# Loads of the head by channel halves, and transposes of five norm tiles by DMA, in a decoder block on 8 cores

## The edit

- The head loads x in two pairs around the small vectors; the first w_ada block now waits for the second 128 tokens of x; w_ada comes in the order 2, 0, 3, 1 (scale and shift of channels 0 to 511, then of 512 to 1023), with the first channel halves of the two Q/K blocks of w_in between.
- Scale and shift are made in two halves. Channels 512 to 1023 of tile 0 go unscaled from PSUM into `hT` on ScalarE, and VectorE scales them in place (TM). Q products may start on the first half of the channels, seven of them held open in PSUM, and tile 0 is transposed before the A tasks.
- Tiles 2 and 3 of the first norm and 1 to 3 of the second are transposed by DMA from `xn`/`xn2` into `hT`/`h2T`, four transfers (256 KB each) a tile, issued by SyncE; scale and shift are then applied in place.
- LOOK, AGE, QFIRST and LATE2, which steer the order, have new values.

```diff
--- before.py
+++ after.py
...
 FSTEPS = [(0, 0), (1, 0), (2, 0), (3, 0)] + [(q, t) for q in (3, 0, 1, 2) for t in (1, 2, 3)]
 HALVES = ("Q", "V", "C", "F1", "F2")
-ADA_HEAD = (0, 1, 2, 3)
+ADA_HEAD = (2, 0, 3, 1)
 ADA_MID = (6, 7, 8, 9, 4, 5, 11, 10)
 GATE = (4, 5, 10, 11)
+TURN1 = (2, 3)
+TURN2 = (1, 2, 3)
 
 
 def on_act(task):
 
     k = task[0]
     if k == "T":
-        return task[1] == 0 and task[2] % 2 == 0
+        return task[1] == 0 and (task[2] > 3 or task[2] % 2 == 0)
...
-    return task[0] == "Q" and task[1] == 0 and task[2] < 4
+    return task[0] == "Q" and task[1] == 0 and task[2] < 7
...
-    norm = lambda t: [("T", t, kc) for kc in range(8)]
+    norm = lambda t: [("T", t, kc) for kc in range(8)] if t not in TURN1 else []
...
-    norm2 = lambda t: [("N", t, kc) for kc in range(8)]
+    norm2 = lambda t: [("N", t, kc) for kc in range(8)] if t not in TURN2 else []
...
-    q = [("A", ci) for ci in ADA_HEAD] + norm(0)
-    q += [("Q", 0, m, h) for h in range(2) for m in range(4)] + [("Q", 0, m, h) for m in range(4, 8) for h in range(2)]
+    q = norm(0) + [("A", ci) for ci in ADA_HEAD]
+    q += [("Q", 0, m, h) for h in range(2) for m in range(7)] + [("Q", 0, 7, h) for h in range(2)]
...
-LATE2 = 0
-QFIRST = 2.0
+LATE2 = None
+QFIRST = 1
...
-AGE_A, AGE_D, AGE_S = 1.0, 0.0, 10.0
-LOOK = 80
+AGE_A, AGE_D, AGE_S = 3, 2, 6
+LOOK = 35
...
-            if x[0] in slow and e == "D":
+            if x[0] in slow and e == "D" and (x[0] != "XN" or x[1] != 1):
...
-    links = 6.0
+    links = 4.0
...
+        for b in range(2):
+            sp.dma_start(out=xs[0][b], in_=x_d[b * 128:(b + 1) * 128, :]).then_inc(ld_xs[0][b], 16)
         sp.dma_start(out=vecs[:], in_=vecs_d).then_inc(ld_vecs, 16)
+        for b in range(2, 4):
+            sp.dma_start(out=xs[0][b], in_=x_d[b * 128:(b + 1) * 128, :]).then_inc(ld_xs[0][b], 16)
         sp.dma_start(out=cbf[:], in_=cbf_d).then_inc(ld_cbf, 16)
-        for b in range(4):
-            sp.dma_start(out=xs[0][b], in_=x_d[b * 128:(b + 1) * 128, :]).then_inc(ld_xs[0][b], 16)
         for t in (2, 3):
             for b in range(4):
                 tb = 4 * t + b
                 sp.wait_ge(v_ev, VEV[("XN", 2, b)] if t == 3 else max(VEV[("XN", t1, b1)] for t1 in range(2) for b1 in range(4)))
                 sp.dma_start(out=xs[t][b], in_=x_d[tb * 128:(tb + 1) * 128, :]).then_inc(ld_xs[t][b], 16)
-        sp.wait_ge(p_fill, FILL[("T", 3, 7)])
+        for t in TURN1:
+            sp.wait_ge(p_fill, last_of(("Q", "V", "C"), (t - 2,)))
+            for b in range(4):
+                sp.wait_ge(v_ev, VEV[("XN", t, b)])
+                sp.dma_start(out=hT[t % 2][:, :, b * 128:(b + 1) * 128], in_=xn[:, b, :], transpose=True).then_inc(ld_turn1[t][b], 16)
+        if 3 in TURN1:
+            for b in range(4):
+                sp.wait_ge(ld_turn1[3][b], 16)
+        else:
+            sp.wait_ge(p_fill, FILL[("T", 3, 7)])
...
+        for t in TURN2:
+            sp.wait_ge(p_o, NU)
+            for b in range(4):
+                sp.wait_ge(v_ev, VEV[("NN", t, b)])
+                sp.dma_start(out=h2T[t][:, :, b * 128:(b + 1) * 128], in_=xn2[t][:, b, :], transpose=True).then_inc(ld_turn2[t][b], 16)
...
+        def win_half(f, h, landed):
+            pool.dma_start(out=flat(win[f])[:, 2048 * h:2048 * h + 2048], in_=win_d[f * 128:(f + 1) * 128, 2048 * h:2048 * h + 2048]).then_inc(landed, 16)
...
-            if ci == 1:
+            if ci == ADA_HEAD[0]:
                 pool.wait_ge(ld_xs[0][1], 16)
             pool.dma_start(out=flat(wa_head[ci]), in_=ada_src(ci)).then_inc(ld_wah[ci], 16)
-        for h, landed in ((0, ld_win[3]), (1, ld_win3b)):
-            pool.dma_start(out=flat(win[3])[:, 2048 * h:2048 * h + 2048], in_=win_d[3 * 128:4 * 128, 2048 * h:2048 * h + 2048]).then_inc(landed, 16)
-        for f in (4, 5):
-            win_load(f)
+            if ci == ADA_HEAD[1]:
+                for f in (3, 4):
+                    win_half(f, 0, ld_win[f])
+        for f in (3, 4):
+            win_half(f, 1, ld_winb[f])
+        win_load(5)
...
-        def h_ready(t):
-            pe.wait_ge(v_ev, max(VEV[("T", t, kc)] for kc in range(8) if not on_act(("T", t, kc))))
-            if t == 0:
-                pe.wait_ge(a_ev, max(AEV[("T", 0, kc)] for kc in range(0, 8, 2)))
+        def h_ready(t, hs=(0, 1)):
+            if t:
+                pe.wait_ge(v_ev, max(VEV[("TM" if t in TURN1 else "T", t, kc)] for h in hs for kc in range(4 * h, 4 * h + 4)))
+            else:
+                if 0 in hs:
+                    pe.wait_ge(v_ev, max(VEV[("T", 0, kc)] for kc in (1, 3)))
+                    pe.wait_ge(a_ev, max(AEV[("T", 0, kc)] for kc in (0, 2)))
+                if 1 in hs:
+                    pe.wait_ge(v_ev, max(VEV[("TM", 0, kc)] for kc in range(4, 8)))
...
-                    h_ready(t)
+                    h_ready(t, (0,))
                     if t == 0:
                         pe.wait_ge(ld_win[f], 16)
-                elif t == 0 and f == 3:
-                    pe.wait_ge(ld_win3b, 16)
+                else:
+                    h_ready(t, (1,))
+                    if t == 0:
+                        pe.wait_ge(ld_winb[f], 16)
...
-                act.wait_ge(v_mod1, 2)
                 act.wait_ge(p_fill, FILL[task])
-                act.activation(out=hT[0][:, kc, :], in_=bank_bf(BANK[task]), func=AF.Identity, scale=sm(SM_A1 + kc), bias=sm(SM_S1 + kc)).then_inc(a_ev, 1)
+                if kc > 3:
+                    act.activation(out=hT[0][:, kc, :], in_=bank_bf(BANK[task]), func=AF.Identity).then_inc(a_ev, 1)
+                else:
+                    act.wait_ge(v_mod1, 2)
+                    act.activation(out=hT[0][:, kc, :], in_=bank_bf(BANK[task]), func=AF.Identity, scale=sm(SM_A1 + kc), bias=sm(SM_S1 + kc)).then_inc(a_ev, 1)
...
+            if k == "TM":
+                t, kc = task[1:]
+                if t:
+                    for b in range(4):
+                        dve.wait_ge(ld_turn1[t][b], 16)
+                else:
+                    dve.wait_ge(a_ev, AEV[("T", 0, kc)])
+                dve.tensor_scalar(out=hT[t % 2][:, kc, :], in0=hT[t % 2][:, kc, :], scalar1=sm(SM_A1 + kc), scalar2=sm(SM_S1 + kc), op0=ALU.mult, op1=ALU.add).then_inc(v_ev, 1)
...
-                if ci == 3:
-                    dve.wait_ge(v_ev, max(VEV[("A", c)] for c in ADA_HEAD))
-                    dve.scalar_tensor_tensor(out=sm(SM_A1, 8), in0=sm(SM_MODT + 8, 8), scalar=1.0, in1=vecs[:, V_G1:V_G1 + 8], op0=ALU.add, op1=ALU.mult).then_inc(v_mod1, 1)
-                    dve.tensor_copy(sm(SM_S1, 8), sm(SM_MODT, 8)).then_inc(v_mod1, 1)
-                    dve.wait_ge(v_mod1, 2)
+                if ci < 2:
+                    o = 4 * ci
+                    dve.wait_ge(v_ev, max(VEV[("A", ci)], VEV[("A", ci + 2)]))
+                    dve.scalar_tensor_tensor(out=sm(SM_A1 + o, 4), in0=sm(SM_MODT + 8 + o, 4), scalar=1.0, in1=vecs[:, V_G1 + o:V_G1 + o + 4], op0=ALU.add, op1=ALU.mult).then_inc(v_mod1, 1)
+                    dve.tensor_copy(sm(SM_S1 + o, 4), sm(SM_MODT + o, 4)).then_inc(v_mod1, 1)
+                    dve.wait_ge(v_mod1, 2 * ci + 2)
...
-                dve.wait_ge(p_fill, FILL[task])
+                if t in TURN2:
+                    for b in range(4):
+                        dve.wait_ge(ld_turn2[t][b], 16)
+                else:
+                    dve.wait_ge(p_fill, FILL[task])
                 dve.wait_ge(v_ev, VEV[("AF",)])
                 if t == 0:
                     dve.wait_ge(p_fill, last_of(("Q", "V", "C"), (3,)))
-                dve.tensor_scalar(out=h2T[t][:, kc, :], in0=bank_bf(BANK[task]), scalar1=sm(SM_A2 + kc), scalar2=sm(SM_S2 + kc), op0=ALU.mult, op1=ALU.add).then_inc(v_ev, 1)
+                dve.tensor_scalar(out=h2T[t][:, kc, :], in0=h2T[t][:, kc, :] if t in TURN2 else bank_bf(BANK[task]), scalar1=sm(SM_A2 + kc), scalar2=sm(SM_S2 + kc), op0=ALU.mult, op1=ALU.add).then_inc(v_ev, 1)
```

More of the change, by code:

```diff
@@ L151, in took @@
             return {"AU": 0.065, "AL": 0.107, "AR": 0.05}[k] + 0.836e-3 * 2 * (512 - qlo_of(t[1]))
+        if k == "N" and t[1] in TURN2:
+            return 0.5
         return {"X": 0.97, "XR": 0.49, "T": 0.68, "Q": 0.5, "QB": 0.575, "QE": 0.535, "RS": 0.5, "NS": 0.97, "NR": 0.5, "N": 0.68, "F1": 0.5}[k]
+    if k == "N" and t[1] in TURN2:
+        return 0.25
     if k == "VA":
@@ L167, in took @@
     if k == "A":
-        return 0.61 if t[1] in GATE else (0.5 if t[1] == 3 else 0.09)
-    return {"X": 1.14, "XN": 0.665, "T": 0.455, "QB": 0.665, "V": 0.6, "SC": 0.08, "SA": 0.08, "AF": 0.3, "W": 1.2, "O": 0.67, "NS": 1.15, "NN": 0.67,
+        return 0.61 if t[1] in GATE else (0.4 if t[1] < 2 else 0.09)
+    return {"X": 1.14, "XN": 0.665, "T": 0.455, "TM": 0.25, "QB": 0.665, "V": 0.6, "SC": 0.08, "SA": 0.08, "AF": 0.3, "W": 1.2, "O": 0.67, "NS": 1.15, "NN": 0.67,
             "N": 0.455, "F2": 1.41}[k]
@@ L251, in plan @@
             w = tile_ops(t - 2, Q) if t >= 2 else []
```

(82 more changed lines are left out.)

## The program it belongs to

```python
h = modulate(rms_norm(x, norm1_g), shift1, scale1)      # x (2048, 1024) per core
b_gate, c_gate, u, q, k, v = split(h @ w_in)            # 6 x 512 columns
y_conv = b_gate * causal_depthwise_conv(c_gate * u, conv_w)
q, k = rms_norm per head of 64                          # 8 heads
# stick-breaking attention, per block of 128 queries:
z = q @ k.T * scale;  log_beta = log_sigmoid(z)
rc = reverse cumsum of where(causal, log_beta - z, 0);  log_rem = rc moved by one
a = where(causal, exp(log_beta + log_rem), 0);  y_attn = a @ v
mix = concat(rms_norm(y_conv), rms_norm(y_attn))
x = x + gate1 * (mix @ w_out)
h2 = modulate(rms_norm(x, norm2_g), shift2, scale2)
x = x + gate2 * (square(relu(h2 @ w_ff1)) @ w_ff2)      # 4096 inner columns
# shift, scale, gate (twice) = silu(c) @ w_ada + b_ada
```

## Where the time went without the edit

| | before |
|---|---|
| median of 3 runs | 1000.77 us (1000.01 to 1001.67) |
| the profiled execution | 1002.4 us, span of its slowest core 1000.8 us |
| spans of the 8 cores | 997.1 to 1000.8 us |
| TensorE (PE) busy | 938.3 us, 94% |
| VectorE (DVE) busy | 689.5 us, 69% |
| ScalarE (ACT) busy | 553.7 us, 55% |
| mean granted TensorE clock, by core | 0.984 to 0.996 |

### One profiled run, no edit

How to read it: one execution, slowest core, us unless ns; L and a number is a source line. 1 busy time by engine, 2 the same in 40 slices (tenths; PEclk the granted TensorE clock), 3 DMA queues, 4 the chain that set the end, 5 groups by cost and what they waited for, 6 DMA issues and landing times.

```text
span 1000.8 us, 18523 instructions; the slowest of 8 cores (997.1 to 1000.8 us)
## 1 busy us (share of the span) xinstructions
PE 938.3 (94%) x5152; PEld 413.3 (41%) x5152; DVE 689.5 (69%) x1045; ACT 553.7 (55%) x763; POOL 28.5 (3%) x55
## 2 busy tenths in 40 slices
PE   0389999999999989999999999999999999999998
PEld 0234444444434434343434344444444444444443
DVE  1156967867756888987877787967646666665557
ACT  3167889999898878989888931442231111111110
POOL 3000000000000000000000000000000000000000
PEclk9989999999999999999999999999999999999999
DMA  8998202100622251244454567045054041300013
GB/s 166 159 210 191 85 2 53 33 1 1 149 60 69 90 148 38 44 85 84 82 87 71 91 166 244 22 77 93 1 85 77 9 84 22 64 1 1 22 79 153
DMA packets 15502, 80.07 MB, mean 80 GB/s; under 512 B 1712, under 2 KB 1840, under 8 KB 9648
## 3 DMA queue, kind: packets, MB, share of 16 engines
q0 software_dynamic: 7344, 50.33, 29.1%
q1 hardware_dynamic: 8064, 28.56, 8.0%
HBM read 118.73 MB, written 8.39 MB: 127 GB/s over the span
## 4 chain that ended last, share of the span: by engine, by line
PE 88%; DMA 4%; DVE 3%; issue 3%; ACT 2%; DVEq 0%; SPq 0%; POOL 0%; ACTq 0%; POOLq 0%
PE ps L1061 22%; PE ps L1049 22%; PE ps L984 8%; PE ps L1078 6%; PE ps L1028 5%; PE ps L954 5%; PE ps L1072 5%; PE ps L1109 4%; PE ps L1092 4%; PE ps L971 3%; DMA arena<-w_ada 2%; DMA arena<-x 1%; PE ps L1113 1%; PE ps L940 1%; PE ps L1014 1%
## 5 line engine op out<-in xcount | busy, mean ns | idle before, releaser
L1061 PE MATMUL ps<-arena 128*128 128x512 bf16 x1024 | 228.3, 379 | 1.5 <-DVE arena L1392 1.5
L1049 PE MATMUL ps<-arena 128*128 128x512 bf16 x1024 | 228.6, 379 | 0.2 <-issue 0.2
L1419 DVE TENSOR_TENSOR arena<-arena 128x1024 bf16<-128x1024 f32 (+3 forms) x160 | 169.6, 1060 | 61.3 <-ACT arena L1231 59.6
L1204 ACT ACTIVATE arena<-ps 128x512 f32<-128x512 f32 x96 | 57.2, 597 | 242.0 <-PE ps L1049 240.3
L1216 ACT ACTIVATE arena<-ps 128x1024 f32<-128x1024 f32 (+3 forms) x160 | 143.6, 897 | 31.4 <-PE ps L1113 19.2
L1231 ACT ACTIVATE arena<-ps 128x1024 f32<-128x1024 f32 (+3 forms) x160 | 142.7, 892 | 26.4 <-PE ps L1078 24.5
L1392 DVE TENSOR_TENSOR arena<-arena 128x512 bf16<-128x512 f32 x128 | 88.6, 693 | 96.8 <-ACT arena L1204 93.4
L1224 ACT ACTIVATE arena<-arena 128x1024 bf16<-128x1024 f32 (+3 forms) x160 | 149.2, 932 | 8.7 <-ACT arena L1216 0.4
L1061 PEld LDWEIGHTS ps<-arena 128*128 128x128 bf16 x1024 | 98.2, 98 | 121.3 <-issue 7.0
L1049 PEld LDWEIGHTS ps<-arena 128*128 128x128 bf16 x1024 | 98.7, 98 | 118.4 <-issue 3.4
L1399 DVE TENSOR_TENSOR arena<-ps,arena 128x512 f32<-128x512 f32 x128 | 88.4, 690 | 30.5 <-PE ps L1061 27.8
(11 more groups left out here) (90 smaller groups left out, 642.0 us busy)
## 6 DMA issues: line engine op xcount, KB each, us to landing
arena<-w_ff POOLq DMA_DIRECT2D x28, 1024.0 KB, 14.7
arena<-w_ada POOLq DMA_DIRECT2D x12, 1024.0 KB, 10.2
arena<-x SPq DMA_DIRECT2D x16, 512.0 KB, 10.2
out<-arena SPq DMA_DIRECT2D x15, 512.0 KB, 2.6
arena<-x SPq DMA_DIRECT2D x3, 2048.0 KB, 23.8
arena<-w_in POOLq DMA_DIRECT2D x5, 1024.0 KB, 50.7
arena<-w_out SPq DMA_DIRECT2D x8, 512.0 KB, 4.2
arena<-x POOLq DMA_DIRECT2D x4, 512.0 KB, 42.9
```

What stands on the lines that cost most here:

```text
L1049: last = pe.matmul(bank(BANK[g]), lhsT=ring[base + h][:, kc % 4, ffc * 128:(ffc + 1) * 128], rhs=h2T[t][:, kc, :], start=kc == 0, stop=kc ...
L1061: last = pe.matmul(bank(BANK[g]), lhsT=gT[s % 2][:, ffc, tbi * 128:(tbi + 1) * 128], rhs=ring[base + 2 + h][:, ffc % 4, fh * 512:(fh + 1) ...
L1419: dve.tensor_tensor(out=a_v[n % NA][:, :, qlo:512], in0=u_v[n % 4][:, :, qlo:512], in1=r_v[n % 2][:, :, qlo:512], op=ALU.mult).then_inc(v_ ...
```

## Timing with the edit

Slower: a run takes 2.4% more time than it did.

The change made the kernel slower: 1028.3 us median (1022.49 to 1045.74) against 1001.39 us, ratio 1.0242 with the 95% interval [1.0199, 1.0285]. The ratio leaves out two of the six runs, in which one die was slow, and the median does not; by the ratio the loss is 0.0242 x 1001.4 = 24 us. Of the four runs behind the ratio three took 1022.5 to 1024.3 us and one 1032.3 us; the three alone give 22 us. The profiled execution took 1023.04 us, span 1021.5 us.

What follows compares the result with a forecast made beforehand. The prediction took TensorE to bound the kernel from about 70 us on, and loads before that. It summed 1000.8 - 9 (transposes) - 2.5 (head), with 0 for the order, to 989 us, 8 times in 10 between 982 and 998.

Steps and rivals of the forecast that it cites:

- 9 us won by taking 160 transposes off TensorE: Both norms: 5 tiles of 32 transposes leave TensorE, about 10 us; 9 expected, a little lost to waits for ScalarE in attention.
- 2.5 us won in the head: Start of the kernel: x tiles loaded ahead of the weights remove a gap in weight loading, so the chain is about 2.5 us earlier.
- nothing for the new order: Whole kernel: new ages and shorter look-ahead only reorder the work; given 0, with 3 us either way.
- 98 to 100% busy from 70 us on: TensorE in the page's slices: from about 70 us on, work taken from it shortens the kernel.
- the DMA transposes have cover: Both norms: TensorE's remaining work hides the transfers; four may take about 12 us before anybody waits.
- My strongest way to the other side: Transfers of 5 us or more queue behind weight loads; Q products and FF steps wait 5 us each; 1006 us; slower 0.10.
- The price of 64 ns: TensorE's time per transpose: 28 took 1.79 us, 64 ns each, so 160 come to about 10 us.
- the 12 conv groups: First norm: 12 conv groups of tile 1 or 2, still to do before the next Q, cover the transfers.

## Review

### Why the prediction was wrong

I had forecast 989 us, as a sum of 9 us won by taking 160 transposes off TensorE, 2.5 us won in the head, and nothing for the new order. The kernel takes 1028.3 us (ratio 1.0242, or 24 us more). I had also read TensorE as 98 to 100% busy from 70 us on; the page's digits say only 90% or more, once 80%, and by stretches of 50 us from 100 us on it was busy at 94 to 100% on core 2.

**The main cause: transposing transfers held up by weight loads.** The step that failed was that the DMA transposes have cover, and that the four of a tile may take about 12 us before anybody waits. A transfer with no load beside it landed in 3.0 to 4.8 us. But the four FF weight loads are released by the last output product, at 664.7 us, just when tile 2's last two blocks are issued, and those landed 28.0 and 26.7 us later, with the loads. TensorE waited 18.8 us and then ran 16 matmuls at half clock. With the loads issued only after the transfers, and nothing else changed, the kernel took 1001.3 us, ratio 1.0004. That is 0.0242 - 0.0004 = 0.0238, 24 us (21.8 us on core 2 from the last output product to the end), the whole loss against the kernel before. With the same loads cut into rows an eighth as long, the two transfers landed in 6.7 and 13.3 us and the kernel took 1013.6 us, in one run. My strongest way to the other side named this queueing, but with 5 us a wait, and 1006 us; the wait was 18.8 us, and the chance of 0.10 was too small. I had the durations for better: a load takes 14.7 us to landing by the page before, four are issued together, and the code releases them with the last output product, while transfers of the second norm are still to come.

**The 9 us of the transposes: the number came out, in part by luck.** Without any transposing transfer the ratio was 1.0092, with all of them and the loads held back 1.0004: 0.0088, or 9 us, as in my sum. The price of 64 ns held in the second norm: before, the products behind 32 transposes start 2.2 us after these (672.03 and 674.22 us on core 2), or 6.6 us for three tiles, where my sum has 6.1. The kernel with these 96 on TensorE was 10 us slower than the one with the loads held back (the interval is 11 us wide). In the first norm nothing was won. There 4 us of transposes were paid for with a 7.5 us wait on core 2 for a transfer that met a w_ada load (12.8 us to landing), so the 12 conv groups that I had named as cover did not cover it. Taking those transfers out as well, once the second norm's were out, still moved the time only from 1009.9 to 1010.8 us, within the intervals; the kernel without any transfer has a wait of its own, 4.2 us for w_ff at 590 us on its slowest core, that the kernels with transfers do not have.

**The head lost instead of winning 2.5 us.** By itself (x ahead of the weights, scale and shift in two halves; no transfers, and the old constants of the order) it took 1013.8 us (1.012). I had argued that x ahead of the weights moves the Q chain, and with it the start of attention, 2.5 us earlier. The first half held: on core 2 the last of the eight norm products of Q and K ran at 63.9 us instead of 66.4. The second half failed: attention did not follow. Before, the first scores stood right behind that product (66.9 us), with V products after them; in the new order 19 V matmuls (16 with the head alone) stand in front, the first of them waits for ScalarE until 66.5 us, and the first scores start at 73.1 us (72.2 with the head alone). Meanwhile ScalarE has nothing to do for 5.9 us (its wait ahead of its first attention instruction, at 73.7 us). I counted the work that could move under the loads, and not where the first scores would stand in the new order. That the late start is what costs the time is not shown, though: with the head alone TensorE had started 443 matmuls on core 2 by 100 us, against 440 before. The loss shows later, as 3.4 us less busy time in 100 to 150 us and 5.8 us less in 600 to 650 us, with a wait of 4.4 us for w_ff in it. Why that load comes late stays open. The half clock after the gap at 45 to 49 us is no new cost: 11 Q matmuls took 4.90 us there, but before, on the same core, 28 took 8.68 us after the same kind of gap, and the granted clock in 45 to 50 us is 0.50, the 1.2 GHz level, in both. The Trainium skill, "TensorE: Matmul & The Clock Gate", section "Wait — 56ns, not 53.3ns?", gives 426.7 ns from start to start for 512 columns at that level; the 4.90 us of the 11, or 0.45 us each with the last one's full length in it, agree. Later in the head the clock is lower than before: 0.50 against 0.81 in 66 to 70 us, where 19 V matmuls take 6.6 us and would take 4.1 at full clock (64 take 13.98).

**The new order was not 0 with 3 us either way.** The new constants alone, in the kernel before, took 1014.0 us (1.0124): in 100 to 150 us TensorE's busy time fell from 49.8 to 45.0 us. Together with the head they cost 9 us, less than either alone, and on the slowest core some 6 of the 9 are the wait for w_ff at 590 us and the half clock behind it. These parts do not add up, and the diff does not show what they cost; they had to be run.

The steps as measured, in ratios: head and order 0.0092, all transfers with the loads held back -0.0088, loads not held back 0.0238, together 0.0242. Each is the difference of two kernels in a row, so they meet the total by construction; only the last is one cause by itself.

### What to carry to other kernels

Before a transpose is moved to the DMA engines, look up what else is issued within its time to landing. A small transfer of many small packets is not short beside large loads, and one wait on the semaphores of the transfers, in front of loads that have time, gave 22 to 24 us back here. An order that was tuned for one kernel is a change of its own: run it apart from the change that it came with.

### What the runs showed of the hardware

A transposing transfer of 256 KB within SBUF moved 1056 packets of about 250 bytes (5.25 MB in 21120 packets for 20 transfers) and landed in 3.0 to 4.8 us when no load was issued beside it. Beside four loads of 2 MB read each it took up to 28.0 us, and beside the same bytes in packets an eighth the size 6.7 and 13.3 us, while those loads took 39.6 instead of 27.7 us. In this pair of runs its time to landing beside loads thus followed from its own 66 packets on each of the 16 engines and from how many packets the other queue had there and how large they were. After TensorE's wait of 18.8 us the 16 matmuls that followed took 6.43 us instead of 3.5; the wait cost 3 us more than it lasted.
